# A decode step of two attention branches: pooling of the past keys and values moves from the sample stage into the prompt projection

**Profile.** The page is one execution under the profiler, slowest core; times in us unless marked ns, Lnnn a source line. Parts: engine busy times, 40 slices in busy tenths (PEclk is TensorE's granted clock), DMA queues, the critical chain, the costliest instruction groups (busy, mean ns, idle before and its releaser), DMA issues. The chain is left out here.

```text
span 1982.6 us, 32744 instructions
## 1 busy us (share of the span) xinstructions
PE 1805.0 (91%) x12023; PEld 1580.9 (80%) x12023; DVE 992.9 (50%) x1934; ACT 635.4 (32%) x1373; POOL 462.2 (23%) x438
## 2 busy tenths in 40 slices
PE   5999999799999858878769879999999999899998
PEld 4878787688888734545448679999999999899998
DVE  4746116488788624444335444454445444443543
ACT  3524222366666412333222111111111111444543
POOL 1322103212111142222101012111111110544543
PEclk8999999699999969999869989999999999899999
DMA  4325223123220078888804211121111110221220
GB/s 158 117 95 161 82 92 117 57 83 127 87 76 12 25 248 256 286 305 270 260 21 156 75 48 43 51 54 43 42 42 42 42 42 29 81 75 58 74 74 22
DMA packets 158312, 199.78 MB, mean 101 GB/s; under 512 B 15921, under 2 KB 104130, under 8 KB 158082
## 3 DMA queue, kind: packets, MB, share of 16 engines
q1 hardware_dynamic: 146578, 178.82, 28.1%
q10 hardware_dynamic: 8736, 10.55, 1.7%
q0 software_dynamic: 2896, 9.05, 1.4%
HBM read 163.25 MB, written 39.27 MB: 102 GB/s over the span
## 5 line engine op out<-in xcount | busy, mean ns | idle before, releaser
L2903 PE MATMUL up_bank<-normed_lo,gate_up_hi 128*128 128x384 f32 (+1 forms) x1056 | 346.1, 328 | 7.2 <-DVE gate_up_lo L2945 7.2
L2905 PE MATMUL up_bank<-normed_hi,gate_up_lo 128*128 128x384 f32 (+1 forms) x1056 | 345.8, 328 | 0.0
L2904 PE MATMUL up_bank<-normed_hi,gate_up_hi 128*128 128x384 f32 (+1 forms) x1056 | 345.8, 327 | 0.0
L2903 PEld LDWEIGHTS up_bank<-normed_lo,gate_up_hi 128*128 128x128 f32 x1056 | 198.6, 188 | 7.4 <-DVE gate_up_lo L2945 7.4
L2904 PEld LDWEIGHTS up_bank<-normed_hi,gate_up_hi 128*128 128x128 f32 x1056 | 198.6, 188 | 0.0
L2905 PEld LDWEIGHTS up_bank<-normed_hi,gate_up_lo 128*128 128x128 f32 x1056 | 198.6, 188 | 0.0
L3114 DVE TENSOR_TENSOR normed_lo<-hidden,normed_hi 128x1088 fp32r<-128x1088 f32 x89 | 116.5, 1316 | 151.5 <-ACT normed_hi L3048 151.4
L3095 PE MATMUL down_bank<-normed_lo,normed_hi 128*128 128x384 f32 x528 | 174.1, 330 | 8.8 <-POOL normed_lo L3080 8.6
L2939 POOL TENSOR_TENSOR gate_up_lo<-gate_up_raw,gate_up_hi 128x2048 fp32r<-128x2048 f32 x20 | 92.2, 4610 | 380.6 <-ACT gate_up_hi L2912 380.6
L3080 POOL TENSOR_TENSOR normed_lo<-down_raw,normed_hi 128x256 fp32r<-128x256 f32 x88 | 136.1, 1551 | 184.1 <-ACT normed_hi L3056 184.1
L2917 ACT ACTIVATE silu<-up_bank 128x384 f32<-128x384 f32 (+1 forms) x66 | 31.4, 475 | 451.0 <-PE up_bank L2905 451.0
(11 more groups left out here) (356 smaller groups left out, 3355.4 us busy)
## 6 DMA issues: line engine op xcount, KB each, us to landing
pages<-in_cache_nsa_kv SPq DMA_DIRECT2D x256, 256.0 KB, 4.2
gate_up_raw<-in_w_gate SPq DMA_DIRECT2D x22, 512.0 KB, 4.0
gate_up_raw<-in_w_up SPq DMA_DIRECT2D x22, 512.0 KB, 5.3
down_raw<-in_w_down SPq DMA_DIRECT2D x8, 1408.0 KB, 5.9
w_in_raw<-in_w_in SPq DMA_DIRECT2D x20, 512.0 KB, 5.4
gla_in<-gla_in_rows SPq DMA_DIRECT2D x8, 896.0 KB, 4.5
gla_in_rows<-y SPq DMA_DIRECT2D x24, 256.0 KB, 2.0
x_in<-in_x_prompt SPq DMA_DIRECT2D x8, 512.0 KB, 4.6
```

Of the source, the lines that this page charges most:

```text
L2903: nc.tensor.matmul(out, w_hi, x_lo, start=(k == 0), stop=False)
L2904: nc.tensor.matmul(out, w_hi, x_hi, start=False, stop=False)
L2905: last = nc.tensor.matmul(out, w_lo, x_hi, start=False, stop=(k == KT - 1))
```

**Timings so far.**

| what | value |
|---|---|
| median of 3 runs | 1982.28 us (1981.8 to 1986.55) |
| the profiled execution | 1984.33 us, its span 1982.6 us |
| mean granted TensorE clock | 0.951 |
| TensorE busy | 1805.0 us, 91% of the span |
| VectorE, ScalarE, GpSimd busy | 50%, 32%, 23% |
| DMA traffic | 199.78 MB, mean 101 GB/s |

**Task.**

```python
past = cache_nsa_kv[l][page_table].reshape(DB, past_len, 4, NSA_KV_HEADS, HEAD_DIM)   # k_cmp, v_cmp, k_slc, v_slc
...
# compressed branch: 32 positions are pooled into one key and one value
kc = jnp.einsum('bnckd,c->bnkd', kb, w_pos[0])
vc = jnp.einsum('bnckd,c->bnkd', vb, w_pos[1])
p = softmax(q . kc * SCALE - slopes * dist);  o_c = p . vc
# its probabilities choose blocks of 64 positions, which the selected branch attends to
idx = select_blocks(p_c, q_pos, L)
o_s = selected_branch(q, q_pos, idx, full[:, :, 2], full[:, :, 3], slopes)
o_nsa = g[0] * o_c + g[1] * o_s + g[2] * o_w          # o_w: a window of the last 512 positions
```

**Change tried.** The pages are read twice, half a page each time. During the projection, from its second weight chunk on, 7 groups of pages per 4 steps are loaded (only the compressed streams, 1 KB of a position) into three places, and TensorE pools them between the steps; ScalarE takes the pooled rows of a sequence and SyncE stores them to a new DRAM scratch `cmp_rows`. In the sample stage a page is loaded without these streams, 128 KB, and `L2022` is gone; the pooled rows of all sequences are loaded once at its start. With them at hand, a pair's compressed and window branches run in the pair's own slots, and only its selected branch runs in the slots of the next pair. The projection's ring of PSUM banks goes from 7 to 6, that of the samples from 5 to 6; small constants are loaded by ScalarE's queue in place of SyncE's.

```diff
 # project_stage
+        cmp_ps = ctx.enter_context(nc.psum_tensor("cmp_ps", [P, 2, KV_HEADS * HD], F32))
+        def cmp_groups(m):
+            upto = [min(DEC_BATCH * GROUPS, max(0, n - TILES) * 7 // 4) for n in (m, m + 1)]
+            return range(*upto)
-        ring = turns(nc, ctx, sem, "project_bank", 7, order)
+        ring = turns(nc, ctx, sem, "project_bank", 6, order)
...
+            def load_cmp_group(n):                                   # SyncE, CMP_PLACES = 3
+                slot = n % CMP_PLACES
...
+                if n >= CMP_PLACES:
+                    sp.wait_ge(cmp_read, n - CMP_PLACES + 1)
+                for j, number in enumerate(page_group_numbers(nc, a, page_numbers, n * PAGE_GROUP)):
+                    sp.dma_start(cmp_pages[slot][:, j, :], page_rows(a, number)[:, 0:2 * P]).then_inc(
+                        cmp_landed[slot], 16)
...
+                for n in cmp_groups(m + 1):                          # at the end of SyncE's step m
+                    load_cmp_group(n)
+                for n in cmp_groups(m - 2):
+                    if n % GROUPS == GROUPS - 1:
+                        store_pooled(n // GROUPS)
...
+            def pool_pages(n):                                       # TensorE
+                b, g = divmod(n, GROUPS)
...
+                if b and g == 0:
+                    pe.wait_ge(cmp_taken, b)
+                pe.wait_ge(cmp_landed[slot], 16 * PAGE_GROUP * (n // CMP_PLACES + 1))
+                at = QUADRANT - PAGE_BLOCKS - g * PAGE_BLOCKS
+                for which in range(2):
+                    for j in range(PAGE_GROUP):
+                        last = nc.tensor.matmul(cmp_ps[j * QUADRANT:(j + 1) * QUADRANT, which, :],
+                                                past_window[:, which, at:at + QUADRANT],
+                                                cmp_pages[slot][:, j, which * P:(which + 1) * P], ...)
+                last.then_inc(cmp_read, 1)
...
                 main(m)
+                for n in cmp_groups(m):
+                    pool_pages(n)
 # samples_stage
-        self.page = place(nc, "pages", RING_AT, [P, PAGE_PLACES * PAGE_GROUP, 4 * KV_HEADS * HD])
+        self.page = place(nc, "pages", RING_AT, [P, PAGE_PLACES * PAGE_GROUP, 2 * KV_HEADS * HD])
-        ring = turns(nc, ctx, sem, "sample_bank", 5, order)
+        ring = turns(nc, ctx, sem, "sample_bank", 6, order)
+            sp.dma_start(pooled[:, :, :, :].rearrange("p b s c -> p b (s c)"),
+                         cmp_rows.rearrange("b p c -> p b c")).then_inc(pooled_landed, 16)
...
-                for which in range(2):                               # in page_group, TensorE
-                    for j in range(PAGE_GROUP):
-                        last = nc.tensor.matmul(cmp_ps[j * QUADRANT:(j + 1) * QUADRANT, which, :], ...)
-                last.then_inc(pages_read, 1)
...
+            transpose_kc(0)
+            past_scores(0)
             for pair in range(PAIRS + 1):
                 for slot in range(SLOTS):
-                    if compressed(pair, slot):
-                        transpose_kc(*compressed(pair, slot))
                     if pair < PAIRS:
                         page_group(pair, slot)
                     if scored(pair, slot):
                         page_scores(*scored(pair, slot))
-                    if pair:
-                        tail(pair - 1, slot)
-                    elif slot < len(GLA):
+                    if pair < PAIRS:
+                        early(pair, slot)                            # window keys, block importance, window scores
+                    for key in probs_turned(pair, slot):             # cmp: slot 1, win: slot 9 of the same pair;
+                        turn_probs(key)                              # slc: slots 4 to 8, 10 to 13 of the next
+                    for key in probs_turned(pair, slot - 1):
+                        branch_values(key)
+                    if pair + 1 < PAIRS and slot == SLOTS - 2:
+                        transpose_kc(pair + 1)
+                    if pair + 1 < PAIRS and slot == SLOTS - 1:
+                        past_scores(pair + 1)
+                    if pair == 0 and slot < len(GLA):
                         gla_step(slot)
```

More of the change, by code:

```diff
@@ L175 @@
 UP_RAW_AT = 221120
+NUMBERS_AT = 228224
 NSA_WIDTH = HEADS * HD
@@ L201 @@
 Y_PLACES = 4
+CMP_PLACES = 3
 NORMED = 3 * TILES
@@ L246, in project_stage @@
         w_raw, w_hi, w_lo = [w_raw_0, w_raw_1], [w_hi_0, w_hi_1], [w_lo_0, w_lo_1]
+        for n in range(2):
+            cmp_pages.append(place(nc, f"cmp_pages{n + 1}", UPPER_AT + (2 * KT * BANK + n * D_MODEL) * 4,
+                                   [P, PAGE_GROUP, 2 * KV_HEADS * HD]))
         x_in = [sb(f"x_in{n}", [P, D_MODEL]) for n in range(2)]
@@ L486, in _ @@
             sp.wait_ge(gained_stored, 16)
-        CONSTS = 14
+            for n in range(2):
+                sp.wait_ge(pooled_stored[n], 16 * DEC_BATCH // 2)
+        CONSTS = 13
         @block.gpsimd
@@ L746, in _ @@
                 take_main(m)
+                for n in cmp_groups(m):
+                    if n % GROUPS == GROUPS - 1:
+                        take_pooled(n // GROUPS)
                 if m >= 2:
@@ L959, in load_gla, with load_page_group, load_samples @@
             self.v_landed[n], 16)
[L961 to L977, removed]
+    def load_page_group(self, nc, sp, a, page_numbers, place_, n):
+        for j, number in enumerate(page_group_numbers(nc, a, page_numbers, n)):
+            sp.dma_start(self.page[:, place_ * PAGE_GROUP + j, :], page_rows(a, number)[:, 2 * P:4 * P]).then_inc(
+                self.page_landed[place_], 16)
+    def load_samples(self, sp, a, sample_rows):
         sp.dma_start(self.own_rows[:, :], sample_rows[:, :]).then_inc(self.own_landed, 16)
@@ L1837, in scored, with probs_turned @@
             return divmod(n - 1, SLOTS) if 1 <= n <= PAIRS * SLOTS else None
[L1839 to L1844, removed]
+        def probs_turned(pair, slot):
+            turned = []
+            if pair < PAIRS and slot == 1:
+                turned += [("cmp_T", pair)]
+            if pair < PAIRS and slot == 9:
+                turned += [("win_T", pair, 0), ("win_T", pair, 1)]
+            if pair and slot in SLC_SLOTS:
+                turned += [("slc_T", pair - 1, SLC_SLOTS.index(slot))]
+            return turned
+        order = [("q_T",), ("new_k_T",), ("kc_T", 0), ("cmp", 0), ("new", 0)]
+        places = {}
         for pair in range(PAIRS + 1):
             for slot in range(SLOTS):
-                if compressed(pair, slot):
-                    order += [("kc_T", *compressed(pair, slot))]
                 if pair < PAIRS:
@@ L2008, in page_group @@
                 place = n % PAGE_PLACES
-                for j in range(PAGE_GROUP):
-                    pe.wait_ge(page_landed[place * PAGE_GROUP + j], 16 * (n // PAGE_PLACES + 1))
+                pe.wait_ge(page_landed[place], 16 * PAGE_GROUP * (n // PAGE_PLACES + 1))
                 ring.wait_free(pe, "page_T", pair, slot)
@@ L2013, in page_group, with transpose_kc @@
                     last = nc.tensor.transpose(ring.bank("page_T", pair, slot)[:, j * P:(j + 1) * P],
-                                               page[:, place * PAGE_GROUP + j, 2 * P:3 * P], identity[:, :])
+                                               page[:, place * PAGE_GROUP + j, 0:P], identity[:, :])
                 last.then_inc(ring.is_filled("page_T", pair, slot), 1)
-                if g == 0 and (pair or b):
-                    pe.wait_ge(cmp_taken, 2 * pair + b)
-                at = QUADRANT - PAGE_BLOCKS - g * PAGE_BLOCKS
-                for which in range(2):
-                    for j in range(PAGE_GROUP):
-                        last = nc.tensor.matmul(cmp_ps[j * QUADRANT:(j + 1) * QUADRANT, which, :],
-                                                cmp_window[:, which, at:at + QUADRANT],
-                                                page[:, place * PAGE_GROUP + j, which * P:(which + 1) * P],
-                                                start=(g == 0 and which == 0),
-                                                stop=(g == QUADRANT_PAGES - 1), skip_group_check=True)
-                last.then_inc(pages_read, 1)
-            def transpose_kc(pair, b):
-                pe.wait_ge(cmp_taken, 2 * pair + b + 1)
-                ring.wait_free(pe, "kc_T", pair, b)
-                nc.tensor.transpose(ring.bank("kc_T", pair, b)[:, :PAST_CMP], kc[:, b, :], identity[:, :]).then_inc(
-                    ring.is_filled("kc_T", pair, b), 1)
+            def transpose_kc(pair):
+                if pair == 0:
+                    pe.wait_ge(pooled_landed, 16)
+                ring.wait_free(pe, "kc_T", pair)
+                for b in range(2):
+                    last = nc.tensor.transpose(ring.bank("kc_T", pair)[:, b * P:(b + 1) * P],
+                                               pooled[:, 2 * pair + b, 0, :], identity[:, :])
```

(151 more changed lines are left out.)

399 lines of the change are left out of this document (164 added, 235 removed).

**Effect.** Change in run time: +1.6%.

| what | before | after |
|---|---|---|
| median | 1983.07 us (1981.8 to 1986.55, 4 runs) | 2014.33 us (2011.43 to 2019.02, 4 runs) |
| the profiled execution, its span | 1984.33, 1982.6 us | 2019.02, 2017.3 us |
| first product of the attention stage (`slc_ps`) | 356.8 us | 447.1 us |
| first page turned in the sample stage | 697.8 us | 795.9 us |
| last page turned | 965.1 us | 1023.4 us |

The kernel became slower: 1.0162 times the time before, 95% interval 1.014 to 1.0185. The four lower rows are starts in the two traces, and their differences tell where. The projection became 90.3 us longer. From the start of attention to the first page turned it took 7.8 us more (348.8 against 341.0 us). From the first to the last page turned the sample stage took 227.5 us in place of 267.3, and from there to the output projection 39.4 in place of 61.5: 61.9 us less together.

A forecast was written before the change was run, and what follows sets the result against it. It took TensorE to bound the projection, and pages together with TensorE to bound the sample stage. From 1982 us, 80 less in the samples and 54 more in the projection gave 1956 us, range 1930 to 1984.

The forecast's parts named there:

- 80 us saved in the sample stage: Sample stage: 220 us in place of 300, with pooling products and half the page bytes gone and about 25 us idle left.
- 54 us paid in the projection: Projection: 43.9 us of pooling products plus 10 us for waits and the lost PSUM bank.
- the projection pays the pooling products in full: Projection: TensorE has no holes there, so the 43.9 us of pooling products come back in full.
- page waits and the lost bank in the projection cost 10 us: Projection: 10 us added, as a page lands in 4.2 us at the median, about one projection step.
- half the bytes need half the DMA time: Sample stage: about half of the DMA time, some 125 us, so pages no longer bind beside 195 us of TensorE work.
- earlier branches shorten the last tail: End of the sample stage: compressed and window branches run earlier and shorten the last pair's tail; no separate size given.
- a part of 25 us of idle time: Sample stage: about 25 us of the 61 us of idle time left for the start and the last softmax.
- the way to the slower side: Projection: three places too few, SyncE held up, 64 groups waiting 1.5 us each: 96 us, near 2042; slower overall given 0.12.
- the 26 us of the forecast: Whole kernel: the net gain forecast, 80 us less in the samples against 54 us more in the projection.

**Why the prediction was wrong.**

The prediction added up 80 us saved in the sample stage and 54 us paid in the projection and came to 1956 us; the kernel took 2014.33, 31 us more than before. The main cause is SyncE's time for each page: it loads page numbers into registers and issues the DMAs of the pages one by one, about 3.5 us for a group of four, and the change doubles the number of groups it brings, 128 in place of 64, and of DMAs, 512 in place of 256. For that time their bytes hardly matter: in the samples a page of 256 KB cost SyncE 1.00 us, one of 128 KB 0.96. With each group of four half pages brought by one DMA in both stages, with the same bytes but the pages of the cache in order and no page numbers, the kernel took 1946.72 us, 68 us less. No run kept the page table's order with one DMA; that the order is not the cause is argued from the queue: SyncE waited for only 6.3 of 295 us of the pooling.

- **That the projection pays the pooling products in full: right.** They were put at 43.9 us and took 40.3. With one DMA for a group in the projection, the attention stage began 39.7 us later than before the change.
- **That page waits and the lost bank in the projection cost 10 us: this is the step that failed.** It was worked out from the time that one page takes to land, against the length of a step; the time that SyncE needs to bring it was put at nothing in the sum. What sets the pace is how long SyncE is occupied: 0.47 us for the DMA of a page and 1.5 to 1.8 us for the numbers of four, 8.6 us for two groups and three stores, where the 24 products of a step, 0.23 us apart at 512 columns, take 5.4 us and the pooling products of two groups 1.3. The projection became 90.3 us longer, so beside 40 us of products there were 50 us and not 10. About 29 of them are holes of TensorE (busy 242 of 245 us with one DMA for a group, 263 of 295 us without). The other 21 are the same work at a lower granted clock. The trace shows at one place how the first brings the second: TensorE waited 2.9 us for a page, and for the 7 us after it the granted clock was 0.55, near the lower of its two levels (1.2 and 2.4 GHz). The windows of the kernel after, in the hole, behind it, and later:

```profile
...
198.80:201.70 2.90, 0.07 (x4) 0.00 (x0) 0.58 (x2) 0.22 (x1) 0.89 (x2) 1.00 0.78 254
201.70:209.00 7.30, 7.28 (x39) 5.83 (x40) 2.80 (x8) 2.46 (x6) 0.72 (x1) 0.55 0.52 166
209.20:213.00 3.80, 3.80 (x51) 3.14 (x50) 0.58 (x2) 1.34 (x4) 0.86 (x2) 1.00 0.53 166
...
```

- **That half the bytes need half the DMA time, so pages no longer bind and the sample stage gives 80 us: the first part right, the rest wrong in the same way.** From the first to the last page turned the DMA share was 0.85 of 267.3 us before and 0.54 of 227.5 us after, 227 and 123 us. Even so TensorE waited 24.2 us for pages (35.4 before), and the stage gave 61.9 us; 7.8 more were spent between the start of attention and its first page, which leaves 54. A whole page cost SyncE 1.00 us there, a half page 0.96 us, net of its waits, and before the change too the queue had waited for only 9.3 of its 249 us. Of the 39.8 us that the loop became shorter, the cheaper pages are only about 8 (223 times 0.04). The change also takes the page ring from four groups to eight (`PAGE_PLACES`), so 16 pages fewer were left to issue within the stage, about 16 us at that price; the rest is mainly time before SyncE's first DMA of the loop (11.2 us before, 4.1 after) and behind its last (7.1 and 2.3). With one DMA for a group in the samples alone, the loop took 205.6 us and the kernel 1992.89, 21.4 us less. With one DMA for a group of whole pages in the kernel before, the loop took 253 us and the kernel 1970.25: the pages did bind there, first through SyncE, with the DMA engines, at a share of 0.85 to 0.87, close behind.
- **That earlier branches shorten the last tail: right.** From the last page turned to the output projection the time fell by 22 us, and TensorE's busy time in it from 31.8 to 16.9 us. The start, for which the forecast kept a part of 25 us of idle time, gave back 8: the pooled rows come from DRAM at the start of the stage, which TensorE awaited for 7.0 us, and for 6.3 us more it awaited their keys through ScalarE.
- **That the way to the slower side is a ring of three places that is too short and holds SyncE up, at 2042 us: half right.** SyncE was the place, the ring was not the reason. Three places were enough: with one DMA for a group TensorE waited 1.2 us for pages in the projection. SyncE was not held up by the ring either (3.8 us of waits for the products); it was simply full.

Rivals that fell: traffic (with half the bytes of the projection's pages and as many DMAs the kernel took 2057.0 us, slower still, since each of those DMAs took 469 ns to issue in place of 333) and TensorE's added work (with most of the pooling products left out it took 2011.28 us, 3 us less, where 26 us of products had gone). Whether the lost PSUM bank costs anything was not tried by itself; with one DMA for a group the projection's extra time was the 40 us of the products, which leaves nothing for it.

With one DMA for a group in both kernels the change does bring 23.5 us (1970.25 to 1946.72 us), close to the 26 us of the forecast. That is partly luck: between the traces of those two the samples gave 63.6 us and not 80, the projection cost 40.6 and not 54, and the two errors nearly cancel.

The Trainium skill, "DMA: Bandwidth & Descriptors", section "Issuing engines are not separate DMA queues", says that starting DMAs from several engines only saves the sequencer the time to initiate them, which is usually small beside the DMA. Here it was not small: 0.9 to 1.0 us of SyncE for a page, its number included, stands against 2.2 us from issue to landing, and landings overlap where issues do not. That issuing from a second engine's queue would save this time no run here shows, as none tried it.

Of the 3.5 us for a group, the trace of the kernel after names 0.98 us for the page numbers and 1.33 us for four DMA instructions; the rest are addresses and short pauses. No run took away one of the two parts alone; only that dearer issues (469 in place of 333 ns, with half the bytes) came with 42.7 us more.

**What to carry to other kernels.**

Splitting a transfer in two halves its bytes and doubles its issues. Before counting on the bytes, look at the issuing queue: sum its waits over the stretch, and if they are near zero, as in the samples here already before the change (9.3 of 249 us), the number of DMAs, with what the queue does for each, is the price; here their size counted for little. A queue that other loads and stores share has only its own idle time to give. In the projection before the change that was 141 of 185 us, by the same share an estimated 187 in the 245 us of the pooling, and 64 groups at 3.5 us asked for 224. What did not fit became holes of TensorE, and the holes cost clock as well.

**What the runs showed of the hardware.**

- In the projection, a DMA with an address from a register, to 64 partitions of 1 KB rows, took 469 ns to issue; to 128 partitions, twice the bytes, 333 ns.
- Four half pages in one DMA took 433 ns to issue at the median and 4.5 us to land in the projection, 373 ns and 3.8 to 4.1 us in the samples; one half page 333 ns and 2.2 us.
- The DMA of a page occupied SyncE for 0.47 us, 0.33 us of it the DMA instruction. The four page numbers of a group stood for another 1.5 to 1.8 us ahead of it: one load of 0.30 us, then 0.15 + 0.02 us of register instructions for each number, and pauses.
